# Folding the first norm into the even projection of a backbone step, with the scale's modulation made first

### What is the reference?

```python
def rms_norm(x, w):
    y = xf * lax.rsqrt(jnp.mean(xf * xf, -1, keepdims=True) + NORM_EPS) * w

def modulation(cvec, w, b):
    m = jax.nn.silu(cvec) @ w + b
    return [z[:, None, :] for z in jnp.split(m, N_MOD, axis=-1)]

# block, first half
sh1, sc1, g1, sh2, sc2, g2 = mods
h = rms_norm(x, nw[0]) * (1 + sc1) + sh1
proj = h @ w_in          # split into q, k, v, o, gates and the RWKV columns
qk = jax.nn.silu(centred_dwconv(qk, a_conv_w, a_conv_b))
pb = centred_shift(pb, b_mu)
```

### What was edited?

`stage_begin` goes away and its work is done inside `stage_even_in`. The scale's modulation is made first, and the projection multiplies `x * (1 + scale) * weight` (split into high and low parts) without the reciprocal root and without the shift. The shift is carried as two extra columns (one per stream) of the right-hand side, so that the projection of the shift comes out beside the second half of each unit. The reciprocal root is applied when VectorE takes a unit out of PSUM (`taken`), and ScalarE then adds the shift's projection as a bias (`add_bias`). The first two units are started per k tile before the root and the shift are known: unit 0 whole and unit 1's first half go k by k; the shift's modulation, the sums of squares and the spread are placed between and behind them; then unit 0's two shift columns alternate with unit 1's second half, and both units are reported done together.

```diff
--- before.py
+++ after.py
@@ stage_begin goes away; its work moves into stage_even_in @@
-    def stage_begin(h):
...
-    def stage_even_in(h, qk, vo, pb, gates, scale_at, weight, shift_at):
...
+    def stage_even_in(qk, vo, pb, gates, weight):
...
+        w_of = {(SCALE, 0): arena[:, 0:4 * DM], (SCALE, 1): arena[:, NAR - NW - WB:NAR - NW - WB + 4 * DM],
+                (SHIFT, 0): over(pb)[:, 0:4 * DM], (SHIFT, 1): over(pb)[:, 4 * DM:8 * DM]}
...
+            def mod_w(v, half, landed):
+                sp.dma_start(w_of[v, half].rearrange("p (k n) -> p k n", k=4),
+                             a["mod_w"][0, half * 512:half * 512 + 512, v * DM:(v + 1) * DM].rearrange("(k p) n -> p k n", p=P)
+                             ).then_inc(landed, 16)
+
+            def first_w(s):
+                sp.dma_start(ring[:, s], w[:, :, s * P:(s + 1) * P]).then_inc(w_ready[s], 16)
+            mod_w(SCALE, 0, w_ready[2])
+            mod_w(SCALE, 1, w_ready[3])
+            sp.wait_ge(td_s, X_TURNED)
+            first_w(0)
+            first_w(1)
+            mod_w(SHIFT, 0, lo_in)
+            mod_w(SHIFT, 1, hi_in)
+            for s in (2, 3):
+                sp.wait_ge(unit_done, u0 + s - 1)
+                first_w(s)
...
+            def make(i, half, landed):
+
+                pe.wait_ge(landed, 16)
+                if half == 0 and i:
+                    pe.wait_ge(mod_row, i)
+                weights = w_of[(SCALE, SHIFT)[i], half].rearrange("p (k n) -> p k n", k=4)
+                for k in range(4):
+                    for j in range(4):
+                        mm = E.matmul(acc[32 * j:32 * j + 32], cs_T[:, 4 * half + k, :], weights[:, k, 256 * j:256 * j + 256],
+                                      start=(half == 0 and k == 0), stop=(half == 1 and k == 3))
+                mm.then_inc(unit_done, 1)
+
+            def turn(i):
+                pe.wait_ge(mod_row, i + 1)
+                if i:
+                    pe.wait_ge(mod_added, i)
+                for b in range(2):
+                    mm = E.transpose(turned[:, b * P:(b + 1) * P], modrow[:, b, :], ident)
+                mm.then_inc(mod_turned, 1)
+
+            def products(s, k, halves, cols=0):
+                for n, (m, r) in enumerate(((0, high), (0, low), (1, high))):
+                    for b in halves:
+                        mm = E.matmul(bank[:, 2 * s + b, 0:HT + cols], w_split[:, 2 + s, m, k, :],
+                                      r(k)[:, b * HT:(b + 1) * HT + cols],
+                                      start=k == 0 and n == 0, stop=k == KD - 1 and n == 2)
+                return mm
+
+            def shift_products(s, k):
+                for n, (m, r) in enumerate(((0, high), (0, low), (1, high))):
+                    mm = E.matmul(bank[:, 2 * s + 1, HT:HT + 2], w_split[:, 2 + s, m, k, :], r(k)[:, cols_at],
+                                  start=k == 0 and n == 0, stop=k == KD - 1 and n == 2)
+                return mm
+
...
+            make(0, 0, w_ready[2])
+            make(0, 1, w_ready[3])
+            turn(0)
+            pe.wait_ge(loaded, 16 * nrows[0])
+            pe.wait_ge(dve_chain, MODB_COPIED)
+            for t in range(1, NVT):
+                mm = E.transpose(vec_at(t), rows[:, t, :], ident)
+            mm.then_inc(td_s, 1)
             v = v0 // 2
+            for s in range(2):
+                pe.wait_ge(psum_free[s], v + 1)
+            for k in range(KD):
+                pe.wait_ge(hl_s, k + 1)
+                if k == 0:
+                    pe.wait_ge(wl_s, 1)
+                products(0, k, (0, 1))
+                if k == 0:
+                    pe.wait_ge(wl_s, 2)
+                products(1, k, (0,))
+                if k == 4:
+                    make(1, 0, lo_in)
+                if k == 5:
+                    pe.wait_ge(ad_s, KD - 1)
+                    for c in range(NCH):
+                        mm = E.matmul(sums[:, c:c + 1], rstd[:, chunk(c)], ones[:, 0:1], start=True, stop=True)
+                    mm.then_inc(ss_s, 1)
+            make(1, 1, hi_in)
+            turn(1)
+            for c in range(NCH):
+                pe.wait_ge(dg_s, c + 1)
+                mm = E.matmul(spread[:, chunk(c)], ones, rstd[:, chunk(c)], start=True, stop=True)
+            mm.then_inc(sp_s, 1)
+            pe.wait_ge(hl_s, KD + 1)
+            for k in range(KD):
+                small_mm = shift_products(0, k)
+                mm = products(1, k, (1,), 2)
+            small_mm.then_inc(unit_done, 1)
+            mm.then_inc(unit_done, 1)
+            for s in range(2):
+                unit_split(2 + s, s, KD, high, low, v + 1, (wl_s, s + 3), more=2)
             with pe.Fori(0, NU // 4 - 1) as i:
                 for s in range(4):
+                    unit_split(2 + s % 2, s % 2, KD, high, low, i * 2 + (v + 2 + s // 2), (wl_s, i * 4 + (s + 5)), more=2)
...
+            def high_x(k):
+                for g, c in segs:
+                    ins = A.activation(high(k)[:, c], x[:, k, c], ACT.Copy, scale=amp[:, k, g:g + 1])
+                ins.then_inc(hh_s, 1)
+
+            def row(i):
+                act.wait_ge(unit_done, 4 + 2 * i + 2)
+                A.activation(modrow, pieces(acc), ACT.Copy).then_inc(mod_row, 1)
+
+            def add_bias(n):
+
+                act.wait_ge(psum_free[n % 2], v0 // 2 + n // 2 + 2)
+                rows_of = slice(0, {22: 64, 23: 16}.get(n, P))
+                if n < 23:
+                    dst, at = (qk[:, n, :] if n < 8 else pb[:, n - 8, :]), ((1, PLAT), (0, PCTX))
                 else:
+                    dst, at = (gates if n == 23 else vo[:, n - 24, :]), segs
+                for g, c in at:
+                    ins = A.activation(dst[rows_of, c], dst[rows_of, c], ACT.Sigmoid if n >= 28 else ACT.Identity,
+                                       bias=bias[rows_of, n % 2, g:g + 1])
+                ins.then_inc(ev_s, 1)
...
             for k in range(KD):
+                act.wait_ge(xd_s, k + 1)
+                A.activation(sq(k), x[:, k, :], ACT.Square).then_inc(sq_s, 1)
+            row(0)
+            high_w(0)
+            act.wait_ge(h_s, KD)
+            high_x(0)
+            high_w(1)
+            for k in range(1, KD):
+                high_x(k)
+            act.wait_ge(m_s, 1)
+            A.activation(root, root, ACT.Sqrt).then_inc(rt_s, 1)
+            row(1)
+            act.wait_ge(mod_added, 2)
+            A.activation(shifted_high[:, :, cols_at], mod[:, 0:KD, :], ACT.Copy).then_inc(hh_s, 1)
...
             for n in range(NU):
-                evac(n)
                 if n + 2 < NU:
-                    high(n + 2)
+                    high_w(n + 2)
+                add_bias(n)
                 if 0 < n < 9:
                     silu(n - 1)
+                if n == 9:
+                    act.wait_ge(loaded, 16 * nloads[0])
+                    for e in range(2):
+                        A.activation(dsk[64 * e:64 * e + 64, :], d_all[64 * e:64 * e + 64, e::2], ACT.Copy)
 
...
+            def low_x(k):
+                dve.wait_ge(hh_s, k + 1)
+                for g, c in segs:
+                    ins = V.scalar_tensor_tensor(low(k)[:, c], x[:, k, c], amp[:, k, g:g + 1], high(k)[:, c].bitcast(F32),
+                                                 ALU.mult, ALU.subtract)
+                ins.then_inc(hl_s, 1)
+
+            def taken(n):
+                unit_wait(dve, u0 // 4 + n // 4, n % 4)
+                if n >= 2:
+                    dve.wait_ge(ev_s, n - 1)
+                src, r = twin[n % 2], slice(0, {22: 64, 23: 16}.get(n, P))
+                V.tensor_copy(bias[r, n % 2, :], bank[r, 2 * (n % 2) + 1, HT:HT + 2])
+                if n >= 23:
+                    dst = gates if n == 23 else vo[:, n - 24, :]
+                    ins = V.tensor_tensor(halves2(dst[r, :]), src[r], halves2(rstd[r, :]), ALU.mult)
+                else:
+                    dst = qk[:, n, :] if n < 8 else pb[:, n - 8, :]
+                    for g, b, c, t in parts:
+                        at = t.start + (1 if g else 2)
+                        ins = V.tensor_tensor(dst[r, at:at + t.stop - t.start], src[r, b, c], rstd[r, t], ALU.mult)
+                ins.then_inc(psum_free[n % 2], 1)
 
...
-            def scaled(k):
-                for g, c in segs:
-                    ins = V.scalar_tensor_tensor(h[:, k, c], x[:, k, c], amp[:, k, g:g + 1], spread[:, c], ALU.mult, ALU.mult)
-                ins.then_inc(h_s, 1)
-
-            def low_h(k):
-                dve.wait_ge(hh_s, k + 1)
-                for g, c in segs:
-                    ins = V.scalar_tensor_tensor(narrow_low(k)[:, c], h[:, k, c], mod[:, shift_at + k, g:g + 1],
-                                                 narrow_high(k)[:, c].bitcast(F32), ALU.add, ALU.subtract)
-                ins.then_inc(hl_s, 1)
-
...
+            for k in range(1, 5):
+                squares(k)
+            add(0)
+            dve.wait_ge(mod_added, 1)
```

(226 more changed lines are left out.)

65 lines of the change are left out of this document (29 added, 36 removed).

### What does the profiler show before the change?

How to read it: one execution, slowest core, us unless ns; L and a number is a source line. 1 busy time by engine, 2 the same in 40 slices (tenths; PEclk the granted TensorE clock), 3 DMA queues, 4 the chain that set the end, 5 groups by cost and what they waited for, 6 DMA issues and landing times.

```text
span 2603.8 us, 51180 instructions
## 1 busy us (share of the span) xinstructions
PE 2347.2 (90%) x21286; PEld 2193.5 (84%) x21286; DVE 1329.7 (51%) x2499; ACT 886.3 (34%) x1796; POOL 0.2 (0%) x4
## 2 busy tenths in 40 slices
PE   5999877799888999999977998999987989999998
PEld 4999754688768899999965988888866989999997
DVE  5543274565663533334234677777895353333422
ACT  3322323333332422213132555555564132221312
POOL 0000000000000000000000000000000000000000
PEclk8999796899999999999987999999999999999999
DMA  6222363100001222222225333333344222222222
GB/s 234 74 73 72 116 233 123 43 8 3 4 6 57 65 74 73 74 71 68 75 92 165 97 97 92 97 93 94 98 150 138 76 61 74 74 77 77 59 75 77
DMA packets 320956, 222.02 MB, mean 85 GB/s; under 512 B 11644, under 2 KB 305114, under 8 KB 320474
## 3 DMA queue, kind: packets, MB, share of 16 engines
q1 hardware_dynamic: 261744, 182.97, 23.1%
q10 hardware_dynamic: 58986, 35.85, 4.6%
HBM read 210.46 MB, written 8.34 MB: 84 GB/s over the span
## 4 chain that ended last, share of the span: by engine, by line
PE 77%; DVE 15%; DMA 3%; ACT 2%; issue 2%; DVEq 0%; ACTq 0%; SPq 0%
PE bank L280 50%; PE bank L2464 12%; PE bank L1432 2%; PE bank L2499 1%; DVE arena L1672 1%; PE bank L2503 1%; PE bank L1531 1%; DVE ring_low L2557 1%; PE bank L1549 1%; PE bank L335 1%; DMA arena<-mlstm_rows 1%; DVE arena L1674 1%; DMA ring<-in_mod_w_dram 1%; PE bank L2501 1%; DVE w_split L289 1%
## 5 line engine op out<-in xcount | busy, mean ns | idle before, releaser
L289 DVE TENSOR_TENSOR w_split<-ring,w_split 128x1024 fp32r<-128x1024 f32 (+1 forms) x192 | 230.6, 1202 | 652.0 <-ACT w_split L286 651.7
L280 PE MATMUL bank<-shifted_high,w_split 128*128 128x320 f32 (+1 forms) x2816 | 537.5, 312 | 10.5 <-DVE shifted_low L2085 10.5
L280 PEld LDWEIGHTS bank<-shifted_high,w_split 128*128 128x128 f32 x2816 | 447.5, 190 | 11.0 <-issue 11.0
L286 ACT ACTIVATE w_split<-ring 128x1024 fp32r<-128x1024 f32 (+1 forms) x192 | 199.6, 1041 | 698.3 <-PE bank L280 343.8
L280 PE MATMUL bank<-wide_high,w_split 128*128 128x320 f32 x1920 | 370.1, 312 | 29.4 <-DVE wide_low L1931 12.9
L280 PEld LDWEIGHTS bank<-wide_high,w_split 128*128 128x128 f32 x1920 | 307.0, 191 | 33.9 <-issue 23.4
L280 PE MATMUL bank<-shifted_low,w_split 128*128 128x320 f32 (+1 forms) x1408 | 322.8, 310 | 0.0
L280 PE MATMUL bank<-narrow_high,w_split 128*128 128x320 f32 x1280 | 245.3, 313 | 14.5 <-DVE narrow_low L762 7.2
L280 PEld LDWEIGHTS bank<-shifted_low,w_split 128*128 128x128 f32 x1408 | 240.6, 190 | 0.0
L280 PE MATMUL bank<-wide_low,w_split 128*128 128x320 f32 x960 | 221.1, 311 | 0.0
L280 PEld LDWEIGHTS bank<-narrow_high,w_split 128*128 128x128 f32 x1280 | 203.5, 190 | 17.1 <-issue 10.0
(11 more groups left out here) (437 smaller groups left out, 3094.0 us busy)
## 6 DMA issues: line engine op xcount, KB each, us to landing
ring<-in_ffn_w_in_dram SPq DMA_DIRECT2D x88, 512.0 KB, 3.8
ring<-in_mod_w_dram SPq DMA_DIRECT2D x80, 512.0 KB, 4.9
ring<-in_od_w_in_dram SPq DMA_DIRECT2D x48, 512.0 KB, 4.4
arena<-cumulative_decays ACTq DMA_DIRECT2D x80, 256.0 KB, 3.6
ring<-in_ev_w_in_dram SPq DMA_DIRECT2D x32, 512.0 KB, 3.7
ring<-in_ffn_w_out_dram SPq DMA_DIRECT2D x32, 512.0 KB, 3.8
arena<-in_mod_w_dram SPq DMA_DIRECT2D x4, 2048.0 KB, 22.7
ring<-in_od_w_out_dram SPq DMA_DIRECT2D x16, 512.0 KB, 3.9
```

What stands on the lines that cost most here:

```text
L280: mm = E.matmul(bank[:, 2 * pr + b, 0:HT + more * b], w_split[:, ws, w, k, :], r(k)[:, b * HT:(b + 1) * HT + more * b], start=st and n == ...
L286: return A.activation(w_split[:, ws, 0, 0:kt], ring[:, s, 0:kt], ACT.Copy)
L289: return V.tensor_tensor(w_split[:, ws, 1, 0:kt], ring[:, s, 0:kt], w_split[:, ws, 0, 0:kt].bitcast(F32), ALU.subtract)
```

### How fast was the old version?

| | |
|---|---|
| time, median of 3 runs | 2604.91 us (2603.95 to 2606.21) |
| profiled execution | 2605.54 us, span 2603.8 us |
| PE busy (share of the span) | 2347.2 us (90%) |
| DVE busy | 1329.7 us (51%) |
| ACT busy | 886.3 us (34%) |
| granted TensorE clock, mean | 0.949 |
| chain that ended last, by engine | PE 77%, DVE 15%, DMA 3%, ACT 2%, issue 2% |

### Faster or slower?

New time over old: 0.9933, so faster.

| | before | after |
|---|---|---|
| time, median | 2604.43 us (4 runs, 2598.8 to 2606.2) | 2585.84 us (4 runs, 2585.5 to 2588.9) |
| after / before, 95% interval | | 0.9933 (0.9918 to 0.9948) |
| span of the profiled execution | 2603.8 us | 2587.1 us |
| PE busy, granted clock | 2347.2 us, 0.949 | 2343.1 us, 0.952 |

The kernel became faster by 0.67% (18.6 us between the medians), where 8.5 us were forecast; the lower end of the forecast's range was 2590.5. With the same two kernels timed again the ratio was 0.9941 (0.9927 to 0.9954).

The account below looks back on a forecast made before the run. TensorE bounds the stage from about 62 us, after a serial path. Unit 2 starting 10.4 us earlier, less 0.6 and 1.3 given back, nets about 8.5: 2596.5 us, range 2590.5 to 2602.5.

Parts of the forecast that it names:

- only the time at which the units get going can pay: Projection of the changed stage: its rate stays at 7.05 us a unit, so only an earlier start gains time.
- The merge: Merge of scale and norm weight before the projection: near 28 us instead of 44.38, about 16 us earlier.
- both first units: Units 0 and 1 of the projection: both end near 56 us; before, unit 1 was done at 69.1.
- unit 2's start: Third unit of the projection: starts near 58.7 us instead of 69.1, 10.4 us gained.
- The stall at their joint end: TensorE's wait after units 0 and 1: taking out unit 0 (about 1.3) and unit 2's weight split (1.13), 2.6 us.
- the 72 products of the first stretch: TensorE's products from about 30 us, once the first k tile is split: 10.6 us at 0.147 each.
- The gaps, put at 2 us: TensorE's idle gaps between about 30 and 56 us, while units 0 and 1 run: 2 us.
- the sums, the spread and the last products: Before units 0 and 1 end: sums and spread 2.5 us, 24 large and 24 two-column products about 6.
- What is given back: Losses set against the 10.4 us gained: 0.6 for the wider halves and 1.3 for the last unit.
- The wider halves: Unit halves of the projection that carry the shift's two extra columns: 0.6 us lost in all.
- The tail: Last unit of the projection, taken by two engines one after the other: 1.3 us lost.
- The slower way that was feared: VectorE's added 1.3 us per unit delays 30 units by 0.45 each: 13.5 us lost, about 2610; slower had 0.07.

### Why was the prediction wrong?

**The main cause of what it missed lies outside the stage that was changed: the scan of a later layer lost two stalls, of 3.0 and 2.8 us, because its program came to lie in another place.** The forecast was that only the time at which the units get going can pay. What the change does to the rest of the program was put at nothing, without a reason. But the change makes TensorE's program 46 instructions longer, and so moves the loop of a later layer's scan (`stage_ssd`, a loop of three turns that the diff doesn't touch), which runs 1,350 us later, to another place among the 16 KB blocks in which programs are loaded. Before, TensorE stood still for 3.0 and 2.8 us, two products behind each of the two jumps back to the loop's top, and ran at half clock behind that; after, it doesn't. In one trace of each kernel the scan is 13.7 us of the 16.7 us between the spans (508.8 to 495.1 us). These 13.7 can be added up: the two gaps, 5.8; four falls of the clock fewer (3 instead of 7, two of the four behind the jumps), about 1.7 each, 6.8; and three waits for VectorE at the start of a group's products shorter by 0.33 each, 1.0.

That the gaps come from the place of the loop was shown from both sides. With TensorE's old program moved by 46 instructions that do nothing, the two gaps were gone and the scan took 501.4 us. Moved by 256 instructions, the size of a block if an instruction has 64 bytes, the gaps stayed (507.3 us), so it isn't any move that removes them. With the new kernel made 46 instructions shorter by leaving out products elsewhere, the gaps came back, the scan took 507.7 us instead of 497.3, and the median rose by 5.75 us, where the two gaps are 5.85. In all eight traces a scan with the gaps loads 34 program packets of 16.4 KB and a scan without them 32: one more at each jump. That TensorE waits for just that packet is inferred from this, as the profile names no releaser. The Trainium skill, "Runtime: NRT & Kernel Launch", section Terms, says that an engine's instruction memory is refilled in 16 KiB blocks; the trace agrees, 164 packets for 2.69 MB. "Perfetto Trace Analysis" in the Trainium skill, section The 4-stage abstract model, gives an instruction 64 bytes, hence 256 to a block; no row shows that size directly, but 256 instructions more made one packet more (165 against 164), and the runs moved by 256 and by 46 behave so.

**What of the time is whose.** With the programs of TensorE, VectorE and ScalarE of the old kernel moved to the places of the new one by waits that are already met (ScalarE's to a multiple of 128 instructions only), and nothing else changed, the median fell from 2601.3 to 2594.5 us: 6.8 us, 0.34% (0.21 to 0.48). The new kernel took 2585.9 in the same hour, so 8.6 us are left for the change proper. Both kernels scatter by 6 us over five runs, so this split is good to a few us only. In single traces it looks different: the scan has 13.7 us, and the stage that was changed gains 5.2 in one trace of the new kernel and 6.0 in the other, of which 3.3 and 5.4 are left at the feed-forward behind it, where waits for DMA lie between. That the median of what is left, 8.6, is so near to the 8.5 of the forecast is therefore luck and no proof of its sum.

**The path up to the first units was right in its order and its end, in part by luck.** The merge was forecast near 28 and came at 27.25 us; the first products near 30 and at 30.04; both first units done near 56 and at 56.3; unit 2's start 58.7 and 58.74, so 10.4 us ahead of the old kernel. The stall at their joint end was forecast as 2.6 us (its two terms add up to 2.4) and is about 2.5. But the terms of the forecast between 30 and 56 add up to 54.9, and one of them was too small: the 72 products of the first stretch were put at 10.6 us, the full-speed rate, and took 13.8 (9.47, 1.53 and 2.75 us), since the granted clock was 0.50, the 1.2 GHz level, from 30.0 to 35.5 us. The gaps, put at 2 us, were under 1, the sums, the spread and the last products a little shorter than put, and the 56 held 1.1 us more than its terms: together these made up for it.

**What is given back was mis-sized: 5.1 us instead of 1.9.** The wider halves were put at 0.6 us in all; a unit takes 7.11 instead of 7.05 us, 1.9 over 30 units. The forecast had no slow clock behind the stall: unit 2 took 9.0 us instead of 7.1, another 1.9, with the granted clock at 0.5 in the two microseconds from 60. The tail was right: from the last product to the next stage's first activation 4.5 us instead of 3.2, the 1.3 of the forecast. So the stage's own net is 10.4 - 1.9 - 1.9 - 1.3 = 5.3, and the trace has 5.2, not 8.5. Had nothing else moved, the forecast would have been too high a gain, not too low.

**The slower way that was feared didn't come.** VectorE's added work per unit (1.1 us for what it takes out of PSUM) was to delay every unit by 0.45 us; the units slowed by 0.06, and TensorE waits for VectorE only once, at unit 2.

**What stays open** is why the clock falls behind some gaps of 2.3 us and not behind others, and so why the new kernel's scan was 495.1 and 497.3 us in two traces, and the old kernel's 501.4 with TensorE's program alone moved. The unchanged kernel's two traces differ by a fall, so at least a part of it is chance.

### What carries over to other kernels?

Compare the two traces stage by stage before a gain is put down to the stage that was edited: a lead that grows in untouched code has another cause. Where a loop's body is longer than a block of its engine's program, look for "issue" behind the jump back; here 46 instructions more or less, 1,350 us ahead of it, made or removed 2.5 to 3.0 us at each jump, and padding put into an idle stretch showed it. Count the padding's own time, and leave instructions out as well as putting them in. Don't fold a change of the program's length into the price of what was changed. Where two units are made to end together, look at the clock behind the stall between them: here the stall cost 2.5 us and the clock another 1.9.

### What did the runs show of the hardware that had not been expected?

- The jump back to the loop's top left TensorE idle for 1.0 to 1.6 us in every kernel here, and for another 2.5 to 3.0 us where the loop's top lay as in the kernel before. Its scan then loaded 34 program packets of 16.4 KB instead of 32.
- Waits that are already met are not free. With 60 such instructions of two waits each ahead of it TensorE's first transpose ran at 7.92 us, with 110 (in the other kernel) at 13.30, both behind nothing but the waits: about 0.11 us an instruction, an estimate from these two. With 256 in all the projection began 14.7 us later.
- Behind the six gaps of 2.3 to 2.6 us that every scan has at the start of a group's products, the clock fell 3 to 6 times, by kernel and by run; a fall costs about 1.7 us (in the 7 us from 1480 of the kernel after the granted clock was 0.76 in the mean: 7 x 0.24).
- Half of the products with 322 instead of 320 columns cost 0.06 us in a unit of 48, three times what the two columns would be by the share of their size (2/320 of half of 7.05 us, 0.02 us). In the trace of the kernel after, from 100 to 270 us, the next product started 149.4 ns behind one of 322 columns and 147.0 ns behind one of 320.
